# First chunk of x in four loads ahead of everything, first weights next, later chunks behind them

### Which function is being tuned?

```python
def rmsnorm(x, g):
    y = x * lax.rsqrt(jnp.mean(x * x, axis=-1, keepdims=True) + RMS_EPS)
    return y * g

def conformer_conv_branch(h, w_in, dw, dw_b, ln_g, ln_b, w_out):
    p = jnp.einsum('bsd,de->bse', h, w_in)
    a, b, z = jnp.split(p, 3, axis=-1)
    u = a * jax.nn.sigmoid(b)
    u = lax.conv_general_dilated(u, dw[:, None, :], (1,), [(CONV_WIDTH - 1, 0)],
                                 feature_group_count=CONV_INNER, ...) + dw_b
    u = layernorm(u, ln_g, ln_b)
    u = jax.nn.silu(u) * jax.nn.silu(z)
    return jnp.einsum('bse,ed->bsd', u, w_out)

# per layer: x = x + mixer(rmsnorm(x, norm_g[i]))
```

### What does the change do?

The first chunk of x is loaded in four parts instead of two, with four semaphores, ahead of `prm`. SyncE then waits until the first weight piece has landed before it asks for the second chunk, and for the first part of that before it asks for the third; the bands follow. GpSimd asks for the first two weight pieces when half of the first chunk is in, and for the next two when all of it is. On the three compute engines the squares, sum, root and norms of chunk 1 stand behind the first two blocks of chunk 0, and those of chunk 2 behind the first two blocks of chunk 1.

```diff
-        d_x = [[sem(f"d_x{c}_{i}") for i in range(2)] for c in range(3)]
+        d_x = [[sem(f"d_x{c}_{i}") for i in range(2 if c else 4)] for c in range(3)]
 ... tensor_program
                         proj_b(g, e, c, 1)
-                        if g == 0 and i == 0:
-                            whole_sum(0, 0, 1)
                         proj_b(g, e, c, 0)
                         if g == 0:
-                            if i == 2:
+                            if i == 1:
+                                whole_sum(0, 0, 1)
+                            if i == 3:
                                 whole_sum(0, 0, 2)
-                            if i == 5:
+                            if i == 8:
                                 q.wait_ge(d_pm, 16)
 ... scalar_program: square_x (the same in vector_program: add)
-                    if e % 4 == 0:
-                        q.wait_ge((d_xp if t else d_x)[c][e // 4], 16 * max(t, 1))
+                    part = (d_xp if t else d_x)[c]
+                    w = 8 // len(part)
+                    if e % w == 0:
+                        q.wait_ge(part[e // w], 16 * max(t, 1))
 ... scalar_program
-            q.wait_ge(d_prm, 16)
 ...
                         whole_root(0, 0, 0)
-                        for e in range(NQ):
-                            square_x(0, 0, 1, e)
-                        whole_root(0, 0, 1)
+                        q.wait_ge(d_prm, 16)
 ...
                         tanh_b(g, e, c)
                         if g == 0:
-                            if i == 0:
+                            if i == 1:
+                                for k in range(NQ):
+                                    square_x(0, 0, 1, k)
+                                whole_root(0, 0, 1)
+                            if i == 2:
                                 for k in range(4):
                                     square_x(0, 0, 2, k)
-                            if i == 1:
+                            if i == 3:
                                 for k in range(4, 8):
                                     square_x(0, 0, 2, k)
                                 whole_root(0, 0, 2)
 ... vector_program
                         norm(0, 0, 0)
-                        norm(0, 0, 1, range(0, 4))
                     for i, (e, c) in enumerate(AB):
                         make_u(g, e, c)
                         if g == 0:
-                            if i == 0:
-                                norm(0, 0, 1, range(4, 8))
                             if i == 1:
+                                norm(0, 0, 1)
+                            if i == 3:
                                 norm(0, 0, 2)
 ... gpsimd_program
-            q.wait_ge(d_x[0][0], 16)
-            load(0, "A", 0, 1)
             q.wait_ge(d_x[0][1], 16)
-            load(0, "A", 0, 0)
+            load_ab(0, 0)
+            q.wait_ge(d_x[0][3], 16)
             load_ab(0, 1)
             q.wait_ge(d_x[1][1], 16)
             load_ab(0, 2)
 ... sync_program
             def load_x0(c, i):
-                h = 4 * N[c]
-                q.dma_start(out=x_sb[c][:, 4 * i:4 * i + 4, :].rearrange("r k n -> r (k n)"),
+                w = 8 // len(d_x[c])
+                h = w * N[c]
+                q.dma_start(out=x_sb[c][:, w * i:w * i + w, :].rearrange("r k n -> r (k n)"),
                             in_=x_d[:, 0, XOFF[c] + i * h:XOFF[c] + i * h + h]).then_inc(d_x[c][i], 16)
 ...
+            for i in range(4):
+                load_x0(0, i)
             q.dma_start(out=prm[:], in_=prm_d[:]).then_inc(d_prm, 16)
-            load_x0(0, 0)
-            load_x0(0, 1)
+            q.wait_ge(d_w[PIECE[(0, "A", 0, 1)]], 16)
             load_x0(1, 0)
             load_x0(1, 1)
+            q.wait_ge(d_x[1][0], 16)
+            load_x0(2, 0)
+            load_x0(2, 1)
             load_band(0, 0)
             load_band(0, 1)
-            load_x0(2, 0)
-            load_x0(2, 1)
             load_scales(0)
```

More of the change, by code:

```diff
@@ L1206, in add @@
                 q.wait_ge(m_p, PLACE[("o", g, c, e)] + 1)
-                if L == 0 and e % 4 == 0:
-                    q.wait_ge((d_re if t else d_x)[c][e // 4], 16 * max(t, 1))
+                if L == 0:
+                    part = (d_re if t else d_x)[c]
+                    w = 8 // len(part)
+                    if e % w == 0:
+                        q.wait_ge(part[e // w], 16 * max(t, 1))
                 o, x = bank("o", g, c, e)[:, 0:N[c]], x_sb[c][:, e, :]
```

### What did one profiled run look like?

How to read it: one execution, slowest core, us unless ns; L and a number is a source line. 1 busy time by engine, 2 the same in 40 slices (tenths; PEclk the granted TensorE clock), 3 DMA queues, 4 the chain that set the end, 5 groups by cost and what they waited for, 6 DMA issues and landing times.

```text
span 1814.3 us, 45741 instructions; the slowest of 8 cores (1807.1 to 1814.3 us)
## 1 busy us (share of the span) xinstructions
PE 1774.0 (98%) x17212; PEld 897.1 (49%) x17212; DVE 1125.4 (62%) x1804; ACT 793.9 (44%) x1411; POOL 446.2 (25%) x508
## 2 busy tenths in 40 slices
PE   5999999999999999999999999999999999999997
PEld 2455545555555544444544454554454455445453
DVE  3246697434787832769642488774276964248886
ACT  5125634323665422653432466552265333236433
POOL 2134401122611032720103261102263010226000
PEclk9999999999999999999999999999999999999999
DMA  8775305387524167920517651316883051752223
GB/s 204 147 159 126 67 1 94 55 166 162 153 44 81 28 159 181 244 48 1 82 43 142 147 135 29 74 33 147 207 237 55 1 82 29 145 119 51 44 36 128
DMA packets 123094, 185.28 MB, mean 102 GB/s; under 512 B 13984, under 2 KB 73504, under 8 KB 119040
## 3 DMA queue, kind: packets, MB, share of 16 engines
q0 software_dynamic: 51888, 116.33, 33.9%
q1 hardware_dynamic: 64656, 60.77, 12.0%
q10 hardware_dynamic: 6336, 5.26, 0.9%
HBM read 208.49 MB, written 20.97 MB: 126 GB/s over the span
## 4 chain that ended last, share of the span: by engine, by line
PE 96%; DMA 2%; DVE 1%; issue 0%; SPq 0%; ACT 0%; DVEq 0%; ACTq 0%; POOLq 0%
PE ps L561 25%; PE ps L468 25%; PE ps L600 25%; PE ps L578 12%; PE ps L491 5%; PE ps L423 1%; PE ps L504 1%; PE ps L547 1%; DMA wr<-w 1%; DMA phases<-phases 1%; PE ps L443 0%; DVE x L1024 0%; PE ps L535 0%; DMA x<-x 0%; DVE slot L1024 0%
## 5 line engine op out<-in xcount | busy, mean ns | idle before, releaser
L468 PE MATMUL ps<-slot,wr 128*128 128x512 bf16 (+3 forms) x2304 | 474.5, 361 | 6.9 <-DMA wr<-w 5.1
L561 PE MATMUL ps<-slot,wr 128*128 128x512 bf16 (+4 forms) x2304 | 480.2, 357 | 0.4 <-DVE rr L1062 0.4
L468 PEld LDWEIGHTS ps<-slot,wr 128*128 128x128 bf16 x2304 | 217.9, 98 | 233.6 <-issue 30.7
L561 PEld LDWEIGHTS ps<-slot,wr 128*128 128x128 bf16 x2304 | 220.6, 98 | 219.6 <-issue 9.3
L1321 POOL DMA_DIRECT2D wr<-w x308 | 166.1, 558 | 648.3 <-PE ps L578 414.9
L1037 DVE SCALAR_TENSOR_TENSOR phases<-tmp,ps 128x512 bf16<-128x512 f32 (+2 forms) x144 | 91.4, 636 | 328.6 <-PE ps L468 254.0
L789 ACT ACTIVATE slot<-ps 128x512 bf16<-128x512 f32 (+4 forms) x288 | 158.4, 551 | 222.8 <-PE ps L561 221.3
L776 ACT ACTIVATE tmp<-ps 128x512 f32<-128x512 f32 (+2 forms) x144 | 80.1, 557 | 385.3 <-PE ps L468 367.7
L1332 POOL TENSOR_TENSOR cw<-band,prm_sb 128x1152 bf16<-128x1152 f32 x48 | 104.8, 2188 | 580.6 <-PE ps L491 580.5
L578 PE MATMUL ps<-slot,wr 128*128 128x512 bf16 (+3 forms) x1152 | 247.5, 358 | 0.0
L1218 DVE TENSOR_TENSOR x<-x,ps 128x512 f32<-128x512 f32 (+1 forms) x288 | 178.0, 624 | 106.4 <-PE ps L600 104.7
(11 more groups left out here) (82 smaller groups left out, 1331.4 us busy)
## 6 DMA issues: line engine op xcount, KB each, us to landing
wr<-w POOLq DMA_DIRECT2D x308, 256.0 KB, 8.0
wr<-wps POOLq DMA_DIRECT2D x48, 256.0 KB, 8.3
vreg<-phases SPq DMA_DIRECT2D x128, 88.0 KB, 7.4
phases<-phases SPq DMA_DIRECT2D x120, 88.0 KB, 2.4
x<-x POOLq DMA_DIRECT2D x8, 1024.0 KB, 21.7
phases<-x SPq DMA_DIRECT2D x6, 1024.0 KB, 16.9
out<-x POOLq DMA_DIRECT2D x6, 1024.0 KB, 6.4
out<-x POOLq DMA_DIRECT2D x6, 768.0 KB, 5.4
```

Source lines behind the costliest of these rows:

```text
L468: mm = q.matmul(out=o[:, lo:N[c]], lhsT=wr[:, w, k * 128:k * 128 + 128], rhs=hn(g, c)[:, k, lo:], start=(k == 0), stop=(k == NQ - 1))
L561: mm = q.matmul(out=o[:, lo:N[c]], lhsT=wr[:, w, k * 128:k * 128 + 128], rhs=hn(g, c)[:, k, lo:], start=(k == 0), stop=(k == NQ - 1))
```

### What were the times without the change?

| | |
|---|---|
| time, median of 2 runs | 1815.98 us (1815.95 to 1816.01) |
| profiled execution | 1816.08 us |
| span of the slowest core | 1814.3 us (cores: 1807.1 to 1814.3) |
| granted clock of the cores | 0.997 to 0.998 |
| TensorE busy | 1774.0 us, 98% of the span |
| VectorE / ScalarE / GpSimd busy | 62% / 44% / 25% |
| DMA, first 20 us | 180 GB/s, then 283 GB/s |
| chain that ended last | PE 96%, DMA 2%, DVE 1% |

### What did the forecast say?

TensorE, busy 98% of the span, was taken as the bound, movable only through idle time ahead of the first convolution. 7 us late minus 4 minus up to 1, with some clock lost: about 3 us slower, 1819 us, range 1811 to 1826.

### Did it help?

Run time went up by 0.56%.

The changed kernel is slower: 1828.22 us median of 12 runs against 1816.57 us of 10 runs of the kernel before on the same chips, ratio 1.0056 with a 95% interval of 1.0045 to 1.0067. That is 10.2 us (0.0056 of 1816.6). The profiled execution took 1825.04 us, with a slowest span of 1823.5 us where the kernel before had 1814.3.

What follows compares the result with a forecast made beforehand.

Steps and rivals of the forecast that it cites:

- the lateness put ahead of the convolution: Ahead of the first convolution: 7 us late, minus 4, minus up to 1, some clock lost; about 3 us slower.
- the wait for the shuffled inputs: At the convolution, 58.32 us: TensorE's wait of 4.03 us, of which the forecast took 4 us as given back.
- the clock dip behind it: Behind the convolution's wait: granted clock 0.86 for ten microseconds, about 1.4 us lost; up to 1 us counted as given back.
- The first tiles start about 4.5 us earlier: At the head: first chunk lands near 11.3 us, norms near 15, weights near 16, so first tiles start 4.5 us earlier.
- The second chunk lands near 26 us: Loads at the head: second chunk, asked for near 16 us, lands near 26 instead of 22.48, so TensorE waits.
- From the landing of the last piece to the first norm 4.9 us: Second chunk: the first chunk's 4.9 us from landing to norm, plus 5.4 us of norms, ends near 37, not 33.98.
- The third chunk is 7 us late: Third chunk, squares behind two blocks of the second: norms start near 46 instead of 38.94, end near 50 instead of 43.2.
- Some clock lost in the new gaps: TensorE's new gaps ahead of the convolution: some granted clock lost, no size given, within the net of about 3 us slower.
- TensorE finds the shuffled inputs nearly there: At the convolution: arriving 7 us later, TensorE finds its shuffled inputs nearly there, giving back 4 us of waiting.
- The way to the other side: Rival: second chunk lands by 23 us, norms no later, convolution inputs ready without clock dip; 1813 us, no separate chance given.

### Why was the prediction wrong?

The prediction was 1819 us, range 1811 to 1826. It had the right side (slower), but forecast 3 us where 10 were measured.

The main cause of the outcome is the order of the work, not the order of the loads. With the new order alone and the old loads the kernel took 1827.89 us, ratio 1.0057, as much as with the whole change (1.0056); with the new loads alone and the old order it took 1819.01 us, ratio 1.0011. The order puts squares, sum and root of a chunk behind the last tile that stands ahead of the chunk's own, so TensorE has nothing to run while they are made. Most of the loss hangs on chunk 2: putting its squares, sum, root and norms one tile pair earlier in the changed kernel, with no load touched, gave back 7.6 us (1820.58 us, ratio 1.0014).

The step that failed is the lateness put ahead of the convolution. The forecast was 7 us (the third chunk, chunk 2, late) minus 4 (the wait for the shuffled inputs, gone) minus up to 1 (the clock dip behind it, gone), with the clock lost in the new gaps left without a price. By the medians of the cores the 7 was 12.7 us at the first matmul of output block 2 (47.0 to 59.7 us), the 4 was 3.3 (9.3 us late at the convolution), and behind it another 1.7 came back (7.6 us in the median span; the slowest core keeps 9.2). The 12.7 is 10.6 at the first norm of chunk 2, and another 2 in the first two blocks of chunk 2, which ran partly at half clock; with the gaps filled and no half clock these two blocks took 7.7 us instead of 9.8.

Point by point:

- "The first tiles start about 4.5 us earlier": nearly. By the medians they start 4.0 us earlier (20.7 to 16.7). The first chunk landed at 11.3 us on the slowest core, as forecast.
- "The second chunk lands near 26 us": right. On the slowest core GpSimd, which waits for its last piece, goes on at 25.78 us. But the squares did not wait for it: they begin at 25.72 us, behind the tanh, and on no core was there idle time for data ahead of them.
- "From the landing of the last piece to the first norm 4.9 us": mis-sized, and taken from the wrong place. The 4.9 us were those of the first chunk, where half of the squares had been made before the last piece came. Behind the tanh of chunk 0's last tile all eight squares are still to be made, 4.25 us, before table load, log and exp: 25.72 to 32.82 us, 7.1 us. With the forecast's own terms (26, 4.9 and 5.4) the norms of chunk 1 end at 36.3 us, which was written as 37; they ended at 38.18 on the slowest core and 39.0 in the median. TensorE idles 3.21 us of that, and its sum and first tile go at the pace of squares and norms.
- "The third chunk is 7 us late": mis-sized too. Its first norm comes 10.6 us later (median of the cores, 49.1 against 38.5). The order costs 2.70 us of waiting there, and the tiles ahead of it ran partly at half clock.
- "Some clock lost in the new gaps": named but given no price. The changed kernel stands at half clock for 13.7 us (median of the cores) before the convolution is under way, the kernel before for 1.7. With the gaps filled by matmuls that nobody reads the clock stays at full, and the kernel gains 2.9 us (1824.98 us, ratio 1.0040; the intervals overlap, but the convolution starts 2.7 us earlier too). The Trainium skill, page "TensorE: Matmul & The Clock Gate", section "HAM oscillation — how this bites in real kernels", describes this figure: a wait ahead of each batch of matmuls, and each batch then starting at half rate. This case's trace agrees on the slowest core at the gap of 3.21 us, whose next tile starts at half clock; behind the gap of 2.70 us the first tile starts at full clock, which falls 1.4 us later.
- "TensorE finds the shuffled inputs nearly there": right. The wait (4.03 us on the slowest core, 3.2 in the median) is gone on every core.
- The way to the other side, in which the second chunk comes by 23 us and the kernel is faster, was a wrong rival: with the loads of before and the new order the second chunk comes that early, and the kernel is as slow.

The forecast looked at the right stretch but took the landing of data for what each chunk waits on. The new position of the squares behind the tanh, and of the sum behind the last tile, made a serial chain of ScalarE, TensorE and VectorE work out of what had run under the three tiles behind the sum of chunk 1 and the two behind that of chunk 2.

Not tried: the change with chunk 1's squares and sum put ahead of the last tiles of chunk 0 while the new loads stay. The 2.5 us that remain when chunk 2's preparation stands one tile pair earlier are put down to the gap of 3.21 us ahead of chunk 1, which that kernel still has, and to the stretch at half clock around it; that is read from its trace, and was not isolated.

### What carries over to other kernels?

When a stage prepares its next input on other engines, count what the bottleneck engine still has to run once its own part of the preparation (here the sum) is done. It has to cover the whole chain from there to the first input: here log, exp and norm, 3.21 us, so two tiles of 1.7 us. With two tiles left behind the sum of chunk 2 the wait ahead of that chunk was 0.16 us, with none 2.70. Earlier data at the head gained 4 us at the first tile here, and nothing at the end even with the old order (new loads alone: ratio 1.0011). And a gap of 3 us on TensorE can cost more than its length, because matmuls behind it run at half clock: the two gaps here cost about 2.9 us in that way.

### What did the runs show of the hardware?

A granted clock of 1.00 in the first stretches of a profile is no proof of full speed. On all cores of the kernel before, of the change and of three of the kernels tried, the trace's first record of a granted clock comes at 22.0 to 26.7 us, and until then the matmuls run at half rate although the clock column reads 1.00. The kernel before, core 7, TensorE's timeline:

```profile
20.67 3.36 PE L468 MATMUL ps<-slot,wr 128*128 128x480 bf16 x8 [5.08 <-DMA wr<-w]
23.82 2.62 PE L455 MATMUL ps<-sq,ones 128*128 128x512 bf16 x8
26.29 0.97 PE L468 MATMUL ps<-slot,wr 128*128 128x480 bf16 x4
```

Eight matmuls of 480 columns take 3.36 us, about 0.40 us each (480 columns at 1.2 GHz are 0.40 us); from 26.29 us on they take a little over 0.2. The Trainium skill, page "TensorE: Matmul & The Clock Gate", section "What's actually happening", says that the engine starts at half rate and that activity releases it; these rows agree, 0.40 us against 0.2.

With the new loads and the old order TensorE had to wait 2.86 us for the second chunk after its first tile, and there the first record comes only at 28.9 to 33.6 us. On its slowest core the matmuls of 480 columns start 0.40 us apart up to 33.62 us, where the first record stands, and 0.20 apart from there on. That longer stretch at half rate is a cost that the clock column does not show.

The switch of tables on ScalarE cost its own duration and little more here: in the changed kernel squares end at 29.97 us, the load starts at 29.99, takes 1.28, and the log starts at 31.29. The Trainium skill, page "ScalarE: Activation LUTs", section "What ACT_TABLE_LOAD costs", puts the load at about 1283 ns, which the trace has, and a drain of about 1380 ns with it, which is not to be seen between these instructions.
